# A wait for GpSimd in a gated-delta-rule stage: mask and decay products after the expansion

## The edit

GpSimd waits for the mark "Yx" of chunk c+1 before it builds that chunk's mask C5. As GpSimd works in order, the decay products of chunk c+3 behind it come later too. Nothing is computed differently.

```diff
@@ in slot(c, live) of GpSimd
                 if c == -2:
                     query_squares()
                 if live(c + 1):
+                    DVE.wait(pool, c + 1, "Yx")
                     mask(c + 1, 1, "C5", C5)
                 if live(c + 3):
                     both(c + 3)
```

## The program it belongs to

```python
decay = jnp.exp(jnp.where(incl, g[..., :, None] - g[..., None, :], -jnp.inf))
lmat = jnp.where(strict, jnp.einsum('bhnid,bhnjd->bhnij', k_beta, k) * decay, 0.0)
tmat = lax.linalg.triangular_solve(lmat + eye, jnp.broadcast_to(eye, lmat.shape),
                                   left_side=True, lower=True)
...
def step(s, xs):
    ...
    s = s * jnp.exp(g_last)[..., None, None] + jnp.einsum('bhid,bhiv->bhdv', k_dec, v_new)
    return s, o_c
```

## Where the time went without the edit

| what | value |
|---|---|
| time, median of 3 runs (lowest to highest) | 1221.46 us (1214.99 to 1288.08) |
| span of the profiled execution, slowest of 8 cores | 1215.5 us |
| busy: TensorE, VectorE, ScalarE, GpSimd | 90%, 44%, 25%, 15% of the span |
| the stage of the delta rule | about 616 to 941 us |
| one mask (L763), one decay product (L767), on GpSimd | 2359 ns, about 1898 ns |
| eight expansions (L974), each of eight instructions | 8.75, 7.07, 7.07, 7.07, 7.12, 7.13, 3.81, 1.66 us |
| TensorE's wait for the expansion before L1122, in this stage | 27.0 us in 8 waits |
| VectorE's wait for Lrep before L965, in this stage | 17.7 us in 9 waits |

### Profiler output for the unedited kernel

One profiled execution on the slowest core, in us unless ns is written; L12 is line 12 of the kernel. 1 busy time (PEld: TensorE's weight loads), 2 busy tenths in 40 slices (PEclk: granted clock), 3 DMA queues, 4 the chain that ended last, 5 costly groups with the idle time before them and its releaser, 6 DMA issues. The chain is left out here.

```text
span 1215.5 us, 15734 instructions; the slowest of 8 cores (1194.4 to 1215.5 us)
## 1 busy us (share of the span) xinstructions
PE 1088.6 (90%) x6312; PEld 946.5 (78%) x6312; DVE 539.5 (44%) x1044; ACT 301.3 (25%) x716; POOL 183.9 (15%) x115
## 2 busy tenths in 40 slices
PE   6989999999999999999854988887998679999895
PEld 4758888888888888888844888777888668886895
DVE  5873134443333343332224667777775842221112
ACT  5631021211111111111022234344533522221001
POOL 4620000000000000000032244433321520000000
PEclk9989999999999999999976777789999779999998
DMA  8346333454353334444555623522110840000771
GB/s 227 108 121 184 90 89 100 126 127 129 92 126 89 89 90 124 126 124 109 123 141 131 142 60 72 124 71 71 38 38 19 207 160 1 1 1 1 255 270 40
DMA packets 75079, 128.74 MB, mean 106 GB/s; under 512 B 17632, under 2 KB 50336, under 8 KB 72704
## 3 DMA queue, kind: packets, MB, share of 16 engines
q1 hardware_dynamic: 63392, 114.56, 36.5%
q10 hardware_dynamic: 11616, 13.19, 3.1%
HBM read 110.97 MB, written 15.55 MB: 104 GB/s over the span
## 5 line engine op out<-in xcount | busy, mean ns | idle before, releaser
L487 PE MATMUL proj_acc<-proj_hn_hi,proj_w_hi 128*128 128x512 f32 (+1 forms) x672 | 269.6, 401 | 18.9 <-DVE proj_w_lo L382 13.2
L487 PE MATMUL proj_acc<-proj_hn_lo,proj_w_hi 128*128 128x512 f32 (+1 forms) x672 | 267.2, 398 | 0.0
L487 PE MATMUL proj_acc<-proj_hn_hi,proj_w_lo 128*128 128x512 f32 (+1 forms) x672 | 266.8, 397 | 0.0
L382 DVE TENSOR_TENSOR proj_w_lo<-proj_w_raw,proj_w_hi 128x512 fp32r<-128x512 f32 (+1 forms) x84 | 71.0, 852 | 261.0 <-ACT proj_w_hi L327 260.9
L487 PEld LDWEIGHTS proj_acc<-proj_hn_hi,proj_w_hi 128*128 128x128 f32 (+1 forms) x672 | 126.1, 188 | 52.0 <-issue 15.1
L487 PEld LDWEIGHTS proj_acc<-proj_hn_hi,proj_w_lo 128*128 128x128 f32 (+1 forms) x672 | 126.3, 188 | 31.5 <-issue 1.1
L487 PEld LDWEIGHTS proj_acc<-proj_hn_lo,proj_w_hi 128*128 128x128 f32 (+1 forms) x672 | 126.3, 188 | 30.3 <-issue 0.8
L327 ACT CAST proj_w_hi<-proj_w_raw 128x512 fp32r<-128x512 f32 (+1 forms) x84 | 50.6, 610 | 285.1 <-PE proj_acc L487 222.4
L531 PE MATMUL proj_acc<-proj_hn_own,proj_w_raw 128*128 128x147 f32 (+1 forms) x832 | 109.8, 291 | 3.2 <-DMA proj_w_raw<-in_w_tiles 3.2
L531 PEld LDWEIGHTS proj_acc<-proj_hn_own,proj_w_raw 128*128 128x128 f32 x832 | 108.7, 191 | 4.8 <-issue 3.4
L310 POOL COPY proj_tails<-proj_region 128x3 f32<-128x3 f32 x24 | 4.5, 188 | 507.1 <-DVE proj_region L415 507.1
(11 more groups left out here) (269 smaller groups left out, 1609.0 us busy)
## 6 DMA issues: line engine op xcount, KB each, us to landing
proj_w_raw<-in_w_tiles SPq DMA_DIRECT2D x96, 512.0 KB, 8.6
mixo_ring<-in_w_out_tiles SPq DMA_DIRECT2D x14, 1024.0 KB, 6.7
proj_region<-in_xT SPq DMA_DIRECT2D x16, 512.0 KB, 4.2
gdn_Lrep<-scratch_blocks SPq DMA_DIRECT2D x16, 512.0 KB
scratch_k<-proj_act_out ACTq DMA_DIRECT2D x8, 512.0 KB, 8.8
scratch_v<-proj_act_out ACTq DMA_DIRECT2D x8, 512.0 KB, 8.5
gdn_kv<-scratch_k SPq DMA_DIRECT2D x8, 512.0 KB, 6.9
gdn_kv<-scratch_v SPq DMA_DIRECT2D x8, 512.0 KB, 8.0
```

Of the source, the lines that this page charges most:

```text
L382: DVE.done(dve.tensor_tensor(w_lo[:, i % SPLIT, :, 0:n], raw_quarter(t, q)[:, :, 0:n], w_hi[:, i % SPLIT, :, 0:n].bitcast(F32), ALU.subtract),
L487: last = pe.matmul(acc_of(t, c)[0:n, :], w[:, i, k % QK, 0:n], h[:, k, cut(c)], start=(k == 0 and j == 0), stop=(k == KT - 1 and j == 2))
```

## Measured

Faster: a run takes 1.1% less time than it did.

| | before | after |
|---|---|---|
| median (lowest to highest), 20 runs each | 1221.59 us (1212.53 to 1288.08) | 1208.13 us (1198.93 to 1310.61) |
| ratio to the kernel before | | 0.9894, 95% interval 0.9869 to 0.9919 |
| span of the profiled execution, slowest core | 1215.5 us | 1206.6 us |
| stage of the delta rule, mean of 8 cores | 316.7 us | 305.7 us |

The ratio is worth 13 us of 1221.59. The stage is counted from GpSimd's first memset in it to GpSimd's first product in the next one; it gives 11.0 us of one profiled execution, so most of the time came from there.

The account below looks back on a forecast made before the run. VectorE's slot-to-slot loop in the delta-rule stage was taken to bound, with sending set by the lower matrix: five slots at 3.4 us (17 us) plus about 1 us, from 1221.46 to about 1203.5 us, range 1191 to 1215.

Parts of the forecast that it names:

- The hold would move to the coefficients, the first slipping through and the next two held: Behind the expansion: second and third coefficients held to the end of mask and first decay product; lower matrix 4.6 us after.
- Operations that read PSUM would not be held: VectorE operations reading PSUM, such as the sums behind L1116, ran at 0.69 us beside a mask; no hold expected.
- Each slot would gain 3.4 us: Delta-rule slots: ScalarE's sending of blocks, at 715.23 before, would be set by the lower matrix, ready at 711.7, 3.4 us earlier.
- Five slots would gain: Delta-rule stage: the expansion's excess of 5.4 us stands in five slots; 5 at 3.4 us are 17 us.
- The first and the seventh slot would add about 1 us: First and seventh delta-rule slots, the seventh with an expansion excess of 2.15 us: together about 1 us of gain.
- The case in which no operation is held: Mirror case for the coefficients behind the expansion: none held, saving 5 times 5.4 and 3 us, giving 1191 us.

## Looking back

### Why the prediction held in direction and range, and which terms were mis-sized

The prediction was 1203 us, a gain of 18 us; measured were 1208.13 us and a ratio of 0.9894, a gain of 13 us with an interval of 10 to 16. Direction and range held; the gain was forecast too large.

**Main cause of the outcome.** While GpSimd makes a mask (2.36 us) or a decay product (1.90 us), a VectorE operation that works only in SBUF, begun behind it, lasts until GpSimd's is done. The change took this hold off the eight multiplications of the expansion (7.1 us down to 1.7 us) and put it on the small coefficients right behind them (two of them up from 0.17 to 2.35 and 1.82 us). Of the 5.4 us saved in a slot, 3.6 us were given back before the lower matrix could start. The kernel in which GpSimd waited for the coefficients as well shows it: there no operation was held, the stage of the delta rule took 279.3 us (316.7 before, 305.7 with the change alone), and the ratio was 0.9675 instead of 0.9894. The slots follow VectorE's time from the start of the expansion to the start of the lower matrix. It was 7.7 us before, 5.9 us with the change and 2.2 us without any hold, so 1.8 and 5.4 us less, and slots 1 to 4 were 2.5 and 6.3 us shorter each. What gave the remaining 0.7 to 0.9 us is not shown.

The Trainium skill ("SBUF — State Buffer", section "Who interferes with whom") says that VectorE and GpSimd share a pair of ports, which whoever issues first keeps for its whole instruction; it names VectorE operations with two SBUF inputs, while GpSimd reads SBUF, and tensor_scalar in a two-port mode as those that need it. The coefficients of 8 columns at 2.35 us agree.

**The hold would move to the coefficients, the first slipping through and the next two held.** Right, operation by operation: 0.15, 2.35 and 1.82 us. The lower matrix started 4.2 us after the expansion; 4.6 us was forecast.

**Operations that read PSUM would not be held.** Right. The lower matrix, with one operand in PSUM and one in SBUF, took 2.15 us beside a decay product, and 2.16 us without one. The Trainium skill ("SBUF — State Buffer", section "Who interferes with whom") says that a VectorE operation with at most one SBUF input, outside the two-port modes, does not contend; this row agrees.

**Each slot would gain 3.4 us, because ScalarE sends the blocks that much earlier and the path through memory sets the slot.** This is the term that was mis-sized. ScalarE did send right behind the lower matrix, 8.1 us after the start of the expansion instead of 12.1, but slots 1 to 4 gained 2.5 us (33.6 to 31.1 us in the mean). The step missed what TensorE waits for once ScalarE has copied P4 out of PSUM: its next product (line 1116 of the kernel before) writes into the PSUM banks that the state sum reads, and VectorE makes the state sum behind the held coefficients and the lower matrix. In the kernel before, TensorE had no wait for the state sum in this stretch, as it came to that product later. Now TensorE waited 22.3 us for it from 660 to 860 us, in the mean of 8 cores, where it had waited 26.3 us for the expansion. After such a wait 16 matmuls took 3.76 us at a granted clock of 0.50, against 1.95 us shortly before the wait; the clock had fallen to 0.50 after the wait for the expansion in the kernel before as well, so the change did not spare that cost, it moved it.

Two runs bear this out. With the mask put back ahead of the expansion, TensorE had the expansion 3.3 us earlier than before the change and the lower matrix hardly earlier; it then waited 16.4 us for the state sum, and the kernel was only 0.4% faster (ratio 0.9961). With the state sum put ahead of the lower matrix, the wait for it fell to 7.5 us, but VectorE's wait for the blocks through memory rose from 3.5 to 17.3 us (ratio 0.9864). So the two paths are nearly equal in length, and the forecast priced only the one through memory.

**Five slots would gain.** Four did. In the fifth, two further coefficients are made for the queries; one of them was held 1.74 us by the second decay product, and the lower matrix started 6.1 us after the expansion instead of 0.9. That gave back 5.2 of the 5.5 us saved, and the slot took 33.8 us, as before (34.0).

**The first and the seventh slot would add about 1 us.** The first gave 2.9 us and the seventh lost 0.5 us, 2.4 us together. In the seventh the expansion saved 2.15 us and the held coefficients gave back 2.2 us. The first slot was shorter by 2.1 to 2.9 us in all four kernels that delay GpSimd, whatever stood behind the expansion; which of its parts gave that was not tried, and that it made up for a part of the shortfall of the others was luck.

**The case in which no operation is held was priced at 1191 us**, a gain of 30 us, with 5.4 us for each of five slots. The kernel that does that gained 39 us (3.25% of 1212.17), with slots 1 to 5 shorter by 6.3 us each. TensorE's waits for the expansion and the state sum had come down to 0.8 and 2.9 us, and its granted clock was 0.96 to 0.99 on six of the eight cores, where it had been 0.88 to 0.91 on six before.

### What to carry to other kernels

Where two engines hold each other off, delaying one engine's work moves the hold onto whatever stands next on the other. Look at the operations behind the one that you free, the tiny ones too: here one of 0.17 us took 2.35 us, the length of GpSimd's mask. Place the delayed work beside operations that were seen to run undisturbed: here the same three GpSimd operations left the lower matrix, with an operand in PSUM, at 2.16 us, and having GpSimd wait for the small coefficients too was worth another 26 us. Before counting what an engine gains from getting its input earlier, list everything that its next products wait for.

### What the runs showed that was not expected

GpSimd's power on 16 columns takes 2.90 us and has both operands in SBUF, and yet VectorE's operations with two SBUF inputs run beside it in 0.26 to 0.28 us. From the timeline of core 4 of the kernel before:

```profile
700.39 2.90 POOL L785 TENSOR_TENSOR gdn_rs<-gdn_sse,gdn_mhalf 128x16 f32<-128x16 f32 x1 [16.95 <-DVE gdn_sse L925]
...
701.43 0.27 DVE L965 TENSOR_TENSOR gdn_prod<-gdn_Lrep,gdn_x 128x104 f32<-128x104 f32 x1
702.04 0.28 DVE L965 TENSOR_TENSOR gdn_prod<-gdn_Lrep,gdn_x 128x112 f32<-128x112 f32 x1
702.66 0.28 DVE L965 TENSOR_TENSOR gdn_prod<-gdn_Lrep,gdn_x 128x120 f32<-128x120 f32 x1
```

The Trainium skill ("SBUF — State Buffer", section "Who interferes with whom") has VectorE operations with two SBUF inputs contend with a GpSimd instruction that reads SBUF; for the masks and decay products the trace agrees, for this power it does not, and the measurement decides.

Each GpSimd operation held only one of VectorE's. VectorE's busy time and instructions in the expansion at 703.30 us of the same core (length us; busy us and instructions; then granted clock, DMA share, GB/s) show it:

```profile
703.20:705.50 2.30, 2.20 (x1) 0.81 0.00 0
705.70:707.30 1.60, 1.60 (x1) 0.81 0.00 0
707.60:709.20 1.60, 1.60 (x1) 0.81 0.00 0
709.20:710.40 1.20, 1.17 (x6) 0.81 0.00 0
```

One multiplication is under way during the whole of the mask, one during each decay product, and the other five run behind the third of these in about a microsecond. So three GpSimd operations lengthened the expansion by 5.4 us, and the number of GpSimd operations, not only their length, says how many small ones are hit.
